# Gate projection of a hybrid encoder: weights kept as plain float32 and accumulated in four column groups

### Which function is being tuned?

```python
h = rmsnorm(x)                       # (512 tokens, 1024)
proj = h @ w_in                      # 1024 -> N_IN columns
a_qkv, a_z, a_b, a_a, b_x, b_gate, c_q, c_f, c_i, c_g = split(proj)
beta = sigmoid(a_b)                                      # 4 heads
g = -exp(a_A_log) * softplus(a_a + a_dt_bias)            # 4 heads
# everything is float32
```

### What was edited?

The gates' slot is no longer split: its weights go into the array as they were loaded, as plain float32, and XH and XL are read as plain float32 too. Step kk of the eight writes partitions 32j to 32j+7 of the PSUM bank, j = kk mod 4. The copy out of PSUM and the transposes then take all 128 partitions, and one VectorE reduction over the four groups replaces a copy and an addition. The split of slot 0 on ScalarE and GpSimd goes away, and that of slot 3 is placed in the schedule explicitly.

```diff
+GATE_GROUPS = 4
 def splits(n):
     kind = OUTS[SLOTS[n][0]][0]
-    return kind in NARROW or kind in ("w_k", "w_v", "down") or ...
+    return kind in NARROW and kind != "gates" or kind in ("w_k", "w_v", "down") or ...
...
-    out += [("x", 0), ("x", 1), ("w", 0, 0, 1), ("low", 0, 0, 1), ("x", 2), ("x", 3), ("split", 0), ("split", 1), ("w", 1, 0, 1), ("low", 1, 0, 1)]
+    out += [("x", 0), ("x", 1), ("x", 2), ("x", 3), ("split", 0), ("split", 1), ("w", 1, 0, 1), ("low", 1, 0, 1)]
     out += [("split", k) for k in range(2, KC)] + [("w", 2, 0, 1), ("low", 2, 0, 1), ("pasts",), ("consts", 0)]
-    out += first[:5] + got[:2] + first[5:] + [("post", 0)] + got[2:6] + [("exps",)] + got[6:] + [("own",)]
+    out += first[:5] + got[:2] + first[5:] + [("post", 0), ("w", 3, 0, 1), ("low", 3, 0, 1)] + got[2:6] + [("exps",)] + got[6:] + [("own",)]
...
-        gT = sb("gT", [16, L], into=mix_ctx)
+        gT = tmp[:, 7, :]
...
                 if kind == "gates":
-                    both = gate_parts(None)[:, kk]
-                    mm(bank(BANK[g])[0:16, :], both.rearrange("p x n -> p (x n)"), XH[:, kk, :], begins, False)
-                    q = mm(bank(BANK[g])[0:8, :], both[:, 0, :], XL[:, kk, :], False, ends)
+                    j = kk % GATE_GROUPS
+                    o, w = bank(BANK[g])[32 * j:32 * j + 8, :], by_k(buffer(n), kind)[:, k, :]
+                    mm(o, w, XH[:, kk, :].bitcast(F32), kk < GATE_GROUPS, False)
+                    q = mm(o, w, XL[:, kk, :].bitcast(F32), False, kk >= KC - GATE_GROUPS)
...
-                        q = pe.transpose(C[:, c * 16:(c + 1) * 16], gT[:, c * P:(c + 1) * P], ident[0:16, 0:16])
+                        q = pe.transpose(C[:, c * P:(c + 1) * P], gT[:, c * P:(c + 1) * P], ident[:])
...
-                    v.tensor_copy(gT[:], bank(BANK[g])[0:16]).then_inc(*post_dve.did(g, "evac"))
+                    v.tensor_copy(gT, bank(BANK[g])).then_inc(*post_dve.did(g, "evac"))
...
-                    both = C[:, 0:16 * TILES].rearrange("p (c x n) -> p c x n", c=TILES, x=2)
-                    of_tile = gv8.rearrange("p (c n) -> p c n", c=TILES)
-                    v.tensor_copy(of_tile, both[:, :, 0, :]).then_inc(*gate_dve.did(0, "high"))
-                    settle(gate_dve)
-                    v.tensor_tensor(of_tile, both[:, :, 1, :], of_tile, ALU.add).then_inc(*gate_dve.did(0, "rows"))
+                    by_group = C.rearrange("p (c j n) -> p c n j", c=TILES, j=GATE_GROUPS)[:, :, 0:8, :]
+                    v.tensor_reduce(gv8.rearrange("p (c n) -> p c n", c=TILES), by_group, AX_X, ALU.add).then_inc(*gate_dve.did(0, "rows"))
...
-                if n == 0:
-                    f(gate_parts(0), by_k(buffer(n), "gates"), ACT.Copy).then_inc(w_high, 1)
-                    return
...
-                if n == 0:
-                    pool.tensor_tensor(gate_parts(1), by_k(buffer(n), "gates"), gate_parts(0).bitcast(F32), ALU.subtract).then_inc(w_low["pool"], 1)
-                    return
```

More of the change, by code:

```diff
@@ L121, in splits @@
     kind = OUTS[SLOTS[n][0]][0]
-    return kind in NARROW or kind in ("w_k", "w_v", "down") or kind == "up" and n % 5 in UP_SPLIT and n < UP_PLAIN
+    return kind in NARROW and kind != "gates" or kind in ("w_k", "w_v", "down") or kind == "up" and n % 5 in UP_SPLIT and n < UP_PLAIN
 SPLIT = [n for n in range(len(SLOTS)) if splits(n)]
@@ L569, in piece_of @@
             return slice(piece * whole // pieces, (piece + 1) * whole // pieces)
-        def gate_parts(part):
-            both = WH[:, SPLIT_BUFFER[0], 0:2 * KC * 8].rearrange("p (k x n) -> p k x n", k=KC, x=2)
-            return both if part is None else both[:, :, part, :]
         def by_k(ap, kind):
@@ L634, in build @@
         gate_pe = Steps(sem("gate_pe"), [(0, ["turn", "gl"])])
-        gate_dve = Steps(sem("gate_dve"), [(0, ["high", "rows", "arg", "pos", "neg", "bk", "g0", "g", "gk", "gc", "gl", "kd", "be"])])
+        gate_dve = Steps(sem("gate_dve"), [(0, ["rows", "arg", "pos", "neg", "bk", "g0", "g", "gk", "gc", "gl", "kd", "be"])])
         gate_act = Steps(sem("gate_act"), [(0, ["eA", "exp", "ln", "beta", "egc", "ekd", "egl"])])
```

### What did one profiled run look like?

The page is one execution under the profiler, slowest core; times in us unless marked ns, Lnnn a source line. Parts: engine busy times, 40 slices in busy tenths (PEclk is TensorE's granted clock), DMA queues, the critical chain, the costliest instruction groups (busy, mean ns, idle before and its releaser), DMA issues.

```text
span 486.5 us, 6292 instructions; the slowest of 8 cores (482.3 to 486.5 us)
## 1 busy us (share of the span) xinstructions
PE 442.1 (91%) x2131; PEld 305.3 (63%) x2131; DVE 264.7 (54%) x577; ACT 242.8 (50%) x431; POOL 247.6 (51%) x227
## 2 busy tenths in 40 slices
PE   3999999999998799798988999999999999998983
PEld 3687867868755578587867888344545555544542
DVE  0676898572458135575588321311243654756884
ACT  4636788953742743643343526042256445344752
POOL 1365877733524245375666814100158777837632
PEclk9999999999999999799998999999999999998998
DMA  7977241210234223312134212699999989898900
GB/s 216 325 227 270 77 129 44 89 41 2 88 121 139 86 88 116 143 45 88 49 94 162 88 43 71 214 299 330 343 323 297 318 257 287 286 287 280 318 0 25
DMA packets 23767, 81.54 MB, mean 168 GB/s; under 512 B 3118, under 2 KB 4006, under 8 KB 23608
## 3 DMA queue, kind: packets, MB, share of 16 engines
q1 hardware_dynamic: 22722, 78.38, 49.4%
q0 software_dynamic: 800, 2.74, 1.5%
q10 hardware_dynamic: 214, 0.03, 0.0%
HBM read 78.34 MB, written 2.80 MB: 167 GB/s over the span
## 4 chain that ended last, share of the span: by engine, by line
PE 67%; DVE 17%; ACT 8%; issue 6%; DMA 2%; ACTq 0%; DVEq 0%
PE pg L769 49%; PE pm L769 14%; ACT t_tmp L1651 2%; DVE t_uv L1262 2%; DVE t_WL L1171 2%; DVE t_more_WL L1171 2%; ACT L1651 2%; ACT t_WH L1651 1%; PE pm L992 1%; DVE t_uv L1255 1%; DVE t_ug L1255 1%; DMA t_kvT<-in_x_dram 1%; ACT t_more_WH L1651 1%; DVE t_tmp L1502 1%; DMA t_raw<-in_weights_dram 1%
## 5 line engine op out<-in xcount | busy, mean ns | idle before, releaser
L2041 POOL TENSOR_TENSOR t_WL<-t_raw,t_WH 128x512 fp32r<-128x512 f32 (+1 forms) x56 | 98.9, 1777 | 111.3 <-ACT t_WH L1651 111.0
L769 PEld LDWEIGHTS pm<-t_tmp 128*128 128x128 f32 x344 | 48.8, 194 | 16.7 <-issue 7.3
L769 PE MATMUL pm<-t_tmp 128*128 128x128 f32 x344 | 53.4, 281 | 4.6 <-ACT t_tmp L1651 4.6
L1651 ACT ACTIVATE t_tmp<-pm 128x512 f32<-128x512 f32 (+1 forms) x52 | 27.5, 530 | 49.3 <-PE pm L992 29.3
L1651 ACT ACTIVATE t_WH<-t_raw 128x512 fp32r<-128x512 f32 (+2 forms) x59 | 46.3, 806 | 11.2 <-PE pg L769 7.9
L769 PE MATMUL pg<-t_XH,t_WH 128*128 128x512 f32 (+1 forms) x120 | 50.4, 420 | 0.9 <-DVE t_XL L1164 0.8
L769 PE MATMUL pg<-t_XL,t_WH 128*128 128x512 f32 (+1 forms) x120 | 46.9, 390 | 0.0
L2147 POOL TENSOR_TENSOR t_tmp<-t_tmp,t_lev 128x256 f32<-128x256 f32 x40 | 30.3, 766 | 27.4 <-PE pm L992 12.7
L769 PE MATMUL pg<-t_XH,t_WL 128*128 128x512 f32 x112 | 43.8, 391 | 0.0
L1651 ACT ACT_TABLE_LOAD x27 | 34.6, 1283 | 1.7 <-PEq L2299 1.3
L1512 DVE SCALAR_TENSOR_TENSOR t_tmp<-pm,t_tmp 128x256 f32<-128x256 f32 x32 | 13.6, 424 | 39.8 <-PE pm L769 38.9
(11 more groups left out here) (355 smaller groups left out, 1016.7 us busy)
## 6 DMA issues: line engine op xcount, KB each, us to landing
t_raw<-in_weights_dram SPq DMA_DIRECT2D x76, 512.0 KB, 5.1
t_more_raw<-in_weights_dram SPq DMA_DIRECT2D x30, 512.0 KB, 6.7
t_last_raw<-in_weights_dram SPq DMA_DIRECT2D x28, 512.0 KB, 6.7
t_kvT<-in_x_dram SPq DMA_DIRECT2D x4, 512.0 KB, 7.4
t_tmp<-in_mem_prompt_dram SPq DMA_DIRECT2D x1, 1024.0 KB, 12.2
t_memT<-in_mem_cols_dram SPq DMA_DIRECT2D x1, 1024.0 KB, 15.0
t_Kn<-in_cache_mem_k_dram SPq DMA_DIRECT2D x1, 1024.0 KB, 7.4
t_Vn<-in_cache_mem_v_dram SPq DMA_DIRECT2D x1, 1024.0 KB, 8.1
```

The source lines that it names most:

```text
L769: return pe.matmul(out, lhsT, rhs, start=start, stop=stop)
L1651: return act.activation(out, in_, fn, **kw)
L2041: q = pool.tensor_tensor(low_of(n)[:, m], buffer(n)[:, m], high_of(n)[:, m].bitcast(F32), ALU.subtract)
```

### How fast was the old version?

| | |
|---|---|
| time, median of 3 | 490.03 us (489.99 to 490.89) |
| the profiled execution | 488.55 us |
| its span, slowest core | 486.5 us (cores 482.3 to 486.5) |
| PE busy | 442.1 us, 91% of the span |
| DVE, ACT, POOL busy | 264.7, 242.8, 247.6 us |
| chain that ended last | PE 67%, DVE 17%, ACT 8%, issue 6%, DMA 2% |

### What was expected?

TensorE was taken to bound the stretch the change enters. Gates' products at 12.6 us against 6.6, 6.0 longer and taken as about 5.7, gave 495.7 us, 8 times in 10 between 491.8 and 499.0; 0.85 slower.

### What happened to the run time?

The kernel now needs 0.76% more time.

The median of the changed kernel's four executions is 494.1 us, against 490.01 us before. One of the four ran with half the chip at a lower clock (524.76 us); without such executions, as in all that follows, the median is 493.57 us (492.24 to 494.63). That is 1.0076 times the time before, 95% interval 1.0047 to 1.0104, about 3.6 us slower.

The account below looks back on a forecast made before the run.

Parts of the forecast that it names:

- The size of the gates' products: Gates' stretch on TensorE: sixteen plain float32 products plus b_x steps, partly overlapped, 12.6 us, 6.0 longer; about 5.7 us taken.
- discount: Gates' stretch: column groups overlap only a step's last record with the next step's first, 12.6 us instead of 15.1.
- The strongest way to the other side: Gates' steps: matmuls of different groups all run side by side, whatever their order, keeping pace with the blocks; 489.8 us.
- The splits of slot 0 lie off this path: ScalarE's and GpSimd's splits of slot 0 lie off TensorE's path or are worth about 0.2 us.
- what the gates take longer, the end comes later: TensorE after 21.47 us, without a pause: longer gates start all later projections later, and the mixers' chains shift along.

### Why the prediction came out right, with two of its steps wrong

**The main cause.** The change costs about 3.6 us (493.57 against 490.01) in two parts. The plain float32 products of the gates make TensorE's list 2.0 us longer on every core; with the gates' weights in a buffer of their own, so that only this part is left, the kernel took 491.49 us, about 1.7 us above before (ratio 1.0036, 1.0019 to 1.0052). The rest, 2.1 us between the medians, is loads that now wait: the raw buffer of the gates' weights, where they land, was free after their split at 10.4 us before and is now free after their last product at 27.8 us. The load into it and the five that stand with it in SyncE's list slid back by 17 us, and the weight slot behind those landed 17 us later than before, at 46.8 us. The hold alone was put into the kernel before, with the gates' products untouched: with that buffer free only after the gates' last product the time was 492.28 us for 490.0, and with it free only after the last product of the next slot 496.72.

**The size of the gates' products was wrong.** The prediction, 5.7 us more, let only the last record of a step overlap the first of the next, because TensorE's list has a step's four records together: 12.6 us for the stretch, 6.0 more. The stretch took 8.56 us, 1.96 more. TensorE does not keep the list's order between column groups: in the last three steps six records of XH start ahead of any of XL, and twelve records fill 1.84 us. With all steps in one group the same three steps took 33.81 - 28.56 = 5.25 us, 2.9 times as long, and the whole stretch 15.5 us; the prediction's 15.1 us for one after another was good, only its discount was too small. "TensorE: Matmul & The Clock Gate" of the Trainium skill, Part 3, has both the concurrency of column groups, with which this trace agrees, and a strict program order of the starts, with which it does not: the measurement decides.

**The strongest way to the other side was right in its mechanism and wrong in its time.** It held that products of different groups run side by side whatever their order, and gave 489.8 us. They do, but a step's own four records stay in one group and come one after another, 4 x 0.43 = 1.72 us where a step had taken 0.46. Each of the two runs of steps ends with one such step: the first five steps took 5.14 us for 3.82 (the fifth alone 1.81, from 22.42 to 24.23, for 0.49), the last three 1.84 for 1.39; with 0.2 us around the two b_x steps that is the 1.96 us.

**"The splits of slot 0 lie off this path" was the second wrong step.** Their time does; but the split's end was also what set the buffer free, and the prediction put this at nothing. Without it SyncE waited 21.0 us for TensorE, and a weight slot behind two loads of 1 MB took 16.3 us to land, so late that ScalarE stood 6.2 us before its split, with the gates' functions behind it in its list. On core 6 TensorE then idled for 1.92 us, and the clock fell from 2.4 to 1.2 GHz behind it: from 52.00 us ten one-pass products took 3.95 us, where the same ten had taken 2.38 in the kernel before. Products 2.0, wait 2.1, clock 1.6: 5.7 of the 5.76 us by which this core's way from the first gate product to the l2 sums grew. On three cores TensorE had no new wait, and they grew by 2.0 alone.

**The step that held: what the gates take longer, the end comes later.** With one column group in place of four the stretch grew by 6.9 us, the l2 sums came 6.9 us later on every core, and the kernel took 6.9 us longer (498.41 against 491.49, both with the gates' weights in a buffer of their own). TensorE has no new gap between the gates and those sums, so nothing gives time back.

So 495.7 us was near the measured time by luck: a term three times too large (6.0 us for 1.96) stood in for one that was missing.

### What carries over to other kernels?

Before taking an operation away, ask what its end released: here a split off the critical path set a buffer free, and with it a whole queue of loads. A slot that the matrix engine reads straight from its load buffer holds that buffer until the last product; give a small early slot a buffer of its own (here that won back about 2 us of 3.6; the change stayed slower by the rest). Spread small plain float32 products over column groups, and count for the end of each run the records that one group still has to take one after another.

### What was not expected of the hardware?

- Records for different column groups start out of program order: three steps of four records each, twelve in 1.84 us, the XH records of all steps ahead of the XL ones; in one group they come in order, a product of two records every 0.86 us.
- Not every wait cost the clock. With TensorE idle for 0.66 us (cores 0 and 4 of the changed kernel) the granted clock between 44 and 72 us stayed at 1.00; with 1.92 us (core 6) it was 0.94 in the mean, and in the kernel before with the shorter hold a core that idled 1.83 us kept 1.00, one that idled 3.22 us had 0.94.
